# A fused two-block kernel: c_powers ahead of the splits in the state space loop, and the recurrence's norms with positions on the partitions

### Which function is being tuned?

```python
# recurrence: two norms over the 64 channels of a head, at every position
kk = kk / jnp.maximum(jnp.linalg.norm(kk, axis=-1, keepdims=True), 1e-12)
ym = jnp.mean(yf, -1, keepdims=True)
yv = jnp.mean(jnp.square(yf - ym), -1, keepdims=True)
y = (yf - ym) * lax.rsqrt(yv + RWKV_GN_EPS)

# state space model: x[t] = A x[t-1] + B u[t],  y = Re(C x) + d u
y = einsum('bsgp,gcp->bsgc', xs_re, c_re) - einsum('bsgp,gcp->bsgc', xs_im, c_im)
```

### What was edited?

In the state space loop `c4`, the slot copies and the sum move up, each with one weave before or between, and the product with D (`gelu_in`) and three weaves follow; the waits on PE's `y` of the tile before and its `kernel` move along. In the recurrence both norms are summed with the squares as the stationary operand and two columns of `ones_h` as the moving one, which puts positions on the partitions: 4 matmuls of 2 columns instead of one of 512, 8 numbers per partition instead of 512. Maximum, variance, root and reciprocal work on 128x8. DVE then spreads the 8 numbers over 64 columns each (`spread_out`, a copy of 128x512), PE turns that back with 4 transposes (`turn_back`), and DVE's product reads PSUM. The y reciprocal leaves the aside for the generator, and two `next(tail)` change places with weaves.

```diff
@@ rwkv_tensor
-                T.mm(b, ones_h, t1, True, True).then_inc(*PR.step("k_norm", l, j))
+                sums_by_position(T, b, t1).then_inc(*PR.step("k_norm", l, j))
...
                 weave(T, 2)
                 next(tail, None)
+                turn_back(T, t1, VR.after("k_spread", l, j), "kk", "k_inverse", l, j)
                 weave(T, 6)
+                weave(T, 4)
                 next(tail, None)
-                weave(T, 4)
...
+        def sums_by_position(T, b, a):
+            for i in range(QT):
+                m = T.mm(b[:, 2 * i:2 * i + 2], a[:, P * i:P * i + P], ones_h[:, 0:P:RW_N], True, True)
+            return m
+        def turn_back(T, a, ready, reader, name, l, j):
+            b, freed = side.take(VR, reader, l, j)
+            T.wait_ge(freed)
+            T.wait_ge(ready)
+            for i in range(QT):
+                t = T.tr(b[:, P * i:P * i + P], a[:, P * i:P * i + P], ident)
+            t.then_inc(*PR.step(name, l, j))
+        def spread_out(V, o, a):
+            return V.cp(o.rearrange("p (n c) -> p n c", c=RW_N), bc(a, [P, 2 * QT, RW_N], 2))
@@ norm_tensor
+            sums_by_position(T, b, y2).then_inc(*PR.step("spread", l, j))
...
             until(T, "rwgate", l, j)
+            turn_back(T, y2, VR.after("y_spread", l, j), "y_normed", "y_inverse", l, j)
             yield
@@ rwkv_vector
-                V.ts(t1, side.of("norm_floor", l, j), 1e-24, MAX).then_inc(*VR.step("norm_floor", l, j))
+                V.ts(k_root, side.of("norm_floor", l, j)[:, 0:2 * QT], 1e-24, MAX).then_inc(*VR.step("norm_floor", l, j))
                 next(tail, None)
                 weave(V, 2)
+                V.wait_ge(SR.after("k_root", l, j))
+                V.recip(k_root, k_root).then_inc(*VR.step("k_inverse", l, j))
+                V.wait_ge(VR.after("k_inverse", l, j))
+                spread_out(V, t1, k_root).then_inc(*VR.step("k_spread", l, j))
                 V.wait_ge(SR.after("w", l, j))
...
-                V.wait_ge(SR.after("k_root", l, j))
-                V.recip(t1, t1).then_inc(*VR.step())
-                V.wait_ge(VR.last())
-                V.tt(kk, kk, t1, MUL).then_inc(*VR.step("kk", l, j))
+                V.wait_ge(PR.after("k_inverse", l, j))
+                V.tt(kk, kk, side.of("kk", l, j), MUL).then_inc(*VR.step("kk", l, j))
@@ norm_vector
+            V.wait_ge(SR.after("y_root", l, j))
+            V.recip(y_root, y_root).then_inc(*VR.step("y_inverse", l, j))
+            V.wait_ge(VR.after("y_inverse", l, j))
+            spread_out(V, y2, y_root).then_inc(*VR.step("y_spread", l, j))
+            yield
+            until(V, "rwgate", l, j)
+            V.wait_ge(PR.after("y_inverse", l, j))
+            V.tt(yT, yT, side.of("y_normed", l, j), MUL).then_inc(*VR.step("y_normed", l, j))
@@ norm_aside
-            for n in range(QT):
-                V.recip(y2[:, c], y2[:, c]).then_inc(*VR.step("y_inverse", l, j))
-                yield
-            V.tt(yT, yT, y2, MUL).then_inc(*VR.step("y_normed", l, j))
@@ rwkv_scalar, norm_scalar
-                E.act(t1, t1, ACT.Sqrt).then_inc(*SR.step("k_root", l, j))
+                E.act(k_root, k_root, ACT.Sqrt).then_inc(*SR.step("k_root", l, j))
-            E.act(y2, y2, ACT.Sqrt).then_inc(*SR.step("y_root", l, j))
+            E.act(y_root, y_root, ACT.Sqrt).then_inc(*SR.step("y_root", l, j))
@@ ssm_vector, the loop over tiles, behind tmp_p
+                weave(V)
+                    V.tt(c4, bc(C1, m4, 2), over_c(Ar[:, :, gs], J + 1), MUL).then_inc(*VR.step("C", b_))
+                    for part in b_slots:
+                        V.cp(part, bc(bb1[:, gs, :], [P, GB, J // 2, SG], 2)).then_inc(*VR.step("b_slots", b_))
+                weave(V)
+                    V.tt(c4, c4, tp4, ADD).then_inc(*VR.step("C_powers", b_))
...
                 weave(V, 3)
-                    for part in b_slots:
-                        V.cp(part, bc(bb1[:, gs, :], [P, GB, J // 2, SG], 2)).then_inc(*VR.step("b_slots", b_))
-                weave(V, 2)
-                    own(V.tt(c4, bc(C1, m4, 2), over_c(Ar[:, :, gs], J + 1), MUL), "C", b_)
-                    V.tt(c4, c4, tp4, ADD).then_inc(*VR.step("C_powers", b_))
```

More of the change, by code:

```diff
@@ L372, in build @@
         (strictT, strict, inclT, level_all, level1T, reset, low, diff, rw_pos, rw_inv, rw_prev, kk, kx, vv, rr, t1, t2, cum,
-         blocks, tokens, states, ka_rest, rs_q) = views(
+         blocks, tokens, states, ka_rest, rs_q, k_root, y_root) = views(
             ("strictT", P), ("strict", P), ("inclT", C), ("level", 6, P), ("level1T", P), ("reset", NC, C), ("low", S), ("diff", S),
             ("pos", S), ("inv", S), ("prev", S), ("kk", S), ("kx", S), ("vv", S), ("rr", S), ("t1", S), ("t2", S), ("cum", S),
-            ("blocks", 4 * HC, P), ("tokens", 8 * HC, P), ("states", HC, P), ("ka_rest", 4), ("rs_q", S))
+            ("blocks", 4 * HC, P), ("tokens", 8 * HC, P), ("states", HC, P), ("ka_rest", 4), ("rs_q", S), ("k_root", 8), ("y_root", 8))
         abd, bbd, kbd, vbd = (blocks[:, HC * n:HC * n + HC, :] for n in range(4))
@@ L1219, in rwkv_products @@
                 T.held_free = SR.after("y", l, j)
-        def norm_tensor(T, l, j):
[L1222 to L1226, removed]
-                yield
+        def sums_by_position(T, b, a):
[11 more added lines that the diff above has]
+            return V.cp(o.rearrange("p (n c) -> p n c", c=RW_N), bc(a, [P, 2 * QT, RW_N], 2))
+        def norm_tensor(T, l, j):
+            b, freed = side.take(VR, "centre", l, j)
+            T.wait_ge(freed)
+            T.wait_ge(SR.after("y", l, j))
+            T.mm(b, ones_h, yT, True, True).then_inc(*PR.step("centre", l, j))
+            yield
+            b, freed = side.take(VR, "spread", l, j)
+            T.wait_ge(freed)
+            T.wait_ge(SR.after("y_square", l, j))
+            sums_by_position(T, b, y2).then_inc(*PR.step("spread", l, j))
+            yield
             yield
             until(T, "rwgate", l, j)
+            turn_back(T, y2, VR.after("y_spread", l, j), "y_normed", "y_inverse", l, j)
             yield
@@ L1289, in rwkv_vector @@
                 next(tail, None)
-                weave(V, 1)
+                weave(V, 3)
                 next(tail, None)
-                weave(V, 2)
                 for half in range(2):
@@ L1371, in norm_vector @@
             V.wait_ge(PR.after("spread", l, j))
-            V.ts(y2, side.of("spread", l, j), 1.0 / RW_N, MUL, GN_EPS, ADD).then_inc(*VR.step("spread", l, j))
+            V.ts(y_root, side.of("spread", l, j)[:, 0:2 * QT], 1.0 / RW_N, MUL, GN_EPS, ADD).then_inc(*VR.step("spread", l, j))
             yield
+            V.wait_ge(SR.after("y_root", l, j))
+            V.recip(y_root, y_root).then_inc(*VR.step("y_inverse", l, j))
+            V.wait_ge(VR.after("y_inverse", l, j))
+            spread_out(V, y2, y_root).then_inc(*VR.step("y_spread", l, j))
+            yield
+            until(V, "rwgate", l, j)
+            V.wait_ge(PR.after("y_inverse", l, j))
+            V.wait_ge(VR.after("centre", l, j))
+            V.tt(yT, yT, side.of("y_normed", l, j), MUL).then_inc(*VR.step("y_normed", l, j))
             V.aside = chain(V.aside, norm_aside(V, l, j))
             yield
-            until(V, "rwgate", l, j)
-            yield
         def norm_aside(V, l, j):
-            V.wait_ge(SR.after("y_root", l, j))
-            for n in range(QT):
-                c = slice(P * n, P * n + P)
-                V.recip(y2[:, c], y2[:, c]).then_inc(*VR.step("y_inverse", l, j))
-                yield
-            V.wait_ge(VR.after("y_inverse", l, j))
-            V.tt(yT, yT, y2, MUL).then_inc(*VR.step("y_normed", l, j))
-            yield
             V.wait_ge(VR.after("y_normed", l, j))
@@ L2264, in ssm_vector @@
                     V.tt(tp4, bc(C2, m4, 2), over_c(Ai[:, :, gs], J + 1), MUL).then_inc(*VR.step("C2_powers", b_))
+                weave(V)
+                if b_ < NB:
+                    V.wait_ge(GR.after("kernel_zero"))
+                    if b_:
+                        V.wait_ge(PR.after("kernel", b_ - 1, 1))
+                        V.wait_ge(PR.after("y", b_ - 1))
+                    V.wait_ge(VR.after("C1", b_))
+                    V.tt(c4, bc(C1, m4, 2), over_c(Ar[:, :, gs], J + 1), MUL).then_inc(*VR.step("C", b_))
+                    for part in b_slots:
+                        V.cp(part, bc(bb1[:, gs, :], [P, GB, J // 2, SG], 2)).then_inc(*VR.step("b_slots", b_))
+                weave(V)
+                if b_ < NB:
+                    V.wait_ge(VR.after("C", b_))
+                    V.wait_ge(VR.after("C2_powers", b_))
+                    V.tt(c4, c4, tp4, ADD).then_inc(*VR.step("C_powers", b_))
                 if tile >= 0:
```

### Where does the old version spend its time?

The page is one execution under the profiler, slowest core; times in us unless marked ns, Lnnn a source line. Parts: engine busy times, 40 slices in busy tenths (PEclk is TensorE's granted clock), DMA queues, the critical chain, the costliest instruction groups (busy, mean ns, idle before and its releaser), DMA issues.

```text
span 3894.0 us, 45003 instructions
## 1 busy us (share of the span) xinstructions
PE 3748.9 (96%) x18372; PEld 2976.7 (76%) x18372; DVE 1941.2 (50%) x3381; ACT 1371.2 (35%) x2514; POOL 353.7 (9%) x363
## 2 busy tenths in 40 slices
PE   8999999999998999999999998999999999999999
PEld 6878778666786878778666786777878777787887
DVE  5453554433546453554333666557844444544432
ACT  4232332333325232332333433332233444443322
POOL 2211112000221211112000230000000000000000
PEclk9999999999999999999999999999999999999999
DMA  3111112211221111111211223633333333234433
GB/s 144 57 56 49 61 44 66 65 60 49 76 100 65 55 55 55 56 53 60 71 54 44 79 94 123 146 102 109 116 108 107 129 113 104 84 120 153 134 135 116
DMA packets 89742, 337.49 MB, mean 87 GB/s; under 512 B 25664, under 2 KB 26048, under 8 KB 57920
## 3 DMA queue, kind: packets, MB, share of 16 engines
q1 hardware_dynamic: 89536, 334.61, 26.0%
HBM read 303.12 MB, written 31.46 MB: 86 GB/s over the span
## 4 chain that ended last, share of the span: by engine, by line
PE 87%; DVE 8%; ACT 3%; DMA 1%; issue 1%; SPq 0%; ACTq 0%; DVEq 0%
PE bank L151 86%; DVE weights_lo L159 2%; PE bank L154 1%; DVE mix L159 1%; ACT weights_hi L192 1%; DVE t L176 1%; DVE c_powers L159 1%; ACT L192 0%; DVE blocks L167 0%; DMA ld_bc<-in_bc 0%; DVE xlo L159 0%; ACT wide_tmp L192 0%; DVE mix L176 0%; DVE blocks L159 0%; DVE BP L159 0%
## 5 line engine op out<-in xcount | busy, mean ns | idle before, releaser
L151 PE MATMUL bank<-xhi,weights_hi 128*128 128x512 f32 x3072 | 1282.6, 418 | 58.4 <-DVE weights_lo L159 33.6
L159 DVE TENSOR_TENSOR weights_lo<-weights,weights_hi 128x512 fp32r<-128x512 f32 x976 | 694.7, 715 | 1125.7 <-ACT weights_hi L192 1120.7
L151 PE MATMUL bank<-xhi,weights_lo 128*128 128x512 f32 x3072 | 1205.8, 393 | 0.0
L151 PE MATMUL bank<-xlo,weights_hi 128*128 128x512 f32 x3072 | 1201.3, 391 | 0.0
L192 ACT ACTIVATE weights_hi<-weights 128x512 fp32r<-128x512 f32 x976 | 608.9, 627 | 1054.5 <-PE bank L151 1050.8
L151 PEld LDWEIGHTS bank<-xhi,weights_hi 128*128 128x128 f32 x3072 | 581.9, 189 | 195.6 <-issue 49.6
L151 PEld LDWEIGHTS bank<-xhi,weights_lo 128*128 128x128 f32 x3072 | 578.0, 188 | 128.5
L151 PEld LDWEIGHTS bank<-xlo,weights_hi 128*128 128x128 f32 x3072 | 581.5, 189 | 103.0 <-issue 7.7
L151 PEld LDWEIGHTS bank<-mix 128*128 128x128 f32 x1792 | 232.9, 191 | 38.1 <-ACT mix L192 14.5
L151 PE MATMUL bank<-mix 128*128 128x128 f32 x1792 | 237.4, 275 | 12.8 <-ACT mix L192 10.4
L151 PE MATMUL bank<-mix_hi,weights_hi 128*128 128x512 f32 x512 | 205.6, 402 | 8.3 <-DVE mix_lo L159 6.9
(11 more groups left out here) (388 smaller groups left out, 4174.2 us busy)
## 6 DMA issues: line engine op xcount, KB each, us to landing
weights<-in_wide SPq DMA_DIRECT2D x244, 1024.0 KB, 4.9
blocks<-in_narrow SPq DMA_DIRECT2D x20, 512.0 KB, 3.8
spill<-cos SPq DMA_DIRECT2D x36, 256.0 KB, 2.0
spill<-sin SPq DMA_DIRECT2D x36, 256.0 KB, 2.0
head<-spill SPq DMA_DIRECT2D x32, 256.0 KB, 3.8
gate<-spill SPq DMA_DIRECT2D x32, 256.0 KB, 2.7
x_scratch<-mix SPq DMA_DIRECT2D x16, 256.0 KB, 5.5
ld_bc<-in_bc SPq DMA_DIRECT2D x16, 256.0 KB, 3.0
```

The costliest lines, as they stand in the source:

```text
L151: return Nothing() if self.e is None else self.e.matmul(o, lhsT, rhs, start=start, stop=stop)
L159: return Nothing() if self.e is None else self.e.tensor_tensor(o, a, b, op)
```

### How fast was the old version?

| | us |
|---|---|
| median of 3 runs (3898.36 to 3903.43) | 3900.3 |
| the profiled execution | 3895.53 |
| its span in the profile | 3894.0 |
| PE busy (share of the span) | 3748.9 (96%) |
| DVE busy | 1941.2 (50%) |
| ACT busy | 1371.2 (35%) |
| POOL busy | 353.7 (9%) |

### Did it help?

Faster: a run takes 0.93% less time than it did.

The changed kernel takes 3864.23 us (median of 4 runs, 3863.94 to 3865.09) against 3900.51 of the kernel before in the same runs: ratio 0.9907, interval 0.989 to 0.9924. That is 36.3 us less; 31 were forecast. The two profiled executions, which the sum of the prediction was made against, differ by 31.3 us (3895.53 to 3864.22).

What follows compares the result with a forecast made beforehand. PE, busy 96% of the span, bounds the kernel; only its work, idle time or lower clock matter. Loop -22.0 and recurrence -9 make -31 us: 3900.3 - 31 = 3869 us, own range 3860 to 3877, wider range 3853 to 3885.

Steps and rivals of the forecast that it cites:

- Loop, -22: State space loop: PE's waits on `c_powers` go (17.2 us) and with them the lower clock (4.8 us), together 22.0.
- The clock term: State space loop: the lower clock goes from three tiles, 3 x (5.20 - 3.60) = 4.8 us, ends 0 and 4.8.
- Rival 3: State space loop doesn't gain; DVE bounds it and the `c_powers` wait turns into one on `weights_lo`: 3891 us, chance 0.06.
- New waits at the kk turns, 7.05 us per layer: Recurrence: PE waits at each k turn until DVE spreads the roots, 0.8, 3.4, 1.35 and 1.5 us by pair.
- The entry: Latent attention, after the last pair: the turn there adds 0.9 us of wait and 0.43 of work.
- The turn's price: Recurrence on PE: four 128x128 transposes take 0.43 us, 16 turns 6.9; by the skill page 1.1 and 17.6.
- Old waits, all but 1 us of 17.5 per layer: Recurrence: of PE's 17.5 us idle per layer, from the wide work behind `a` to LT, all but 1 goes.
- The cause named for LT's wait: Recurrence, second pair: PE waits until 265.05 for a bank whose reader stood behind the aside's reciprocals, 944 ns each.
- The lower clock, about 1.6 us per layer: Recurrence: if the 3.4 us k wait is followed by the lower clock, each layer pays this, making -7.0.
- a recurrence of -9: Both layers of the recurrence: -10.2 us, or -7.0 with the lower clock, taken as -9; ends -27 and +23.
- rival 1: Recurrence gives nothing: mid-pair waits come from ACT and the turns' waits eat the rest; 3880 us, chance 0.15.
- The prediction's end of -27: Recurrence's best case: no new wait at all, -35.0 + 6.9 + 0.9 = -27 us.

Runs made afterwards that it cites:

- loop_only: Only the state space loop changed, recurrence as in the kernel before: 3872.21 us, 0.9933 of the kernel before.
- k_only: Against the kernel before, only the norm of kk is turned; y's norm and the loop stay as before: 3884.87 us, 0.9973.
- y_only: Against the kernel before, only the norm of y is turned; kk's 3.35 us reciprocals and the loop stay: 3907.31 us, 1.0023.
- k_loop_later: Against k_loop, PE turns kk back one grain (12 wide matmuls, 2.8 us) later: 3849.13 us, 0.9872 of the kernel before.
- k_loop_aside: Against k_loop_later, DVE's aside with the reciprocals of y begins after the four splits behind the blocks: 3842.85 us, 0.9855 of the kernel before.
- rec_only: Only the recurrence changed, state space loop as in the kernel before: 3891.28 us, 0.9982 of the kernel before.
- k_loop: The whole change without its y half (loop changed, kk turned, y's reciprocals kept in the aside): 3861.52 us, 0.9906 of the kernel before.
- both_early: Against the whole change, kk turned back one grain later on PE and y's roots spread right behind the scan on DVE: 3854.46 us, 0.9886.
- after_later: Against the whole change, one edit: kk is turned back one grain later on PE: 3854.40 us, 0.9884 of the kernel before.

### Why was the prediction right, and where it was not?

**Loop, -22.** Right, at -24.2. The wait term was 17.2 and measured 17.3, the first tile kept 0.8 where 1.0 was left. The clock term was 4.8 and the busy time fell by 6.9, of which those 4.8 are the clock and the rest is in part the waits' own. Rival 3 (the wait becomes one on `weights_lo`) fell with loop_only.

**New waits at the kk turns, 7.05 us per layer.** Right: 6.6 (13.2 / 2), with 0.67, 3.27, 1.22 and 1.46 in the four pairs for 0.8, 3.4, 1.35 and 1.5. The entry: 0.73 of idle time for 0.9 (the forecast's own rows give 0.81).

**The turn's price.** 0.39 to 0.43 us, as the row said. The Trainium skill, "TensorE: Matmul & The Clock Gate", Part 4, has 275 ns for one transpose of 128x128, measured on bf16. As the length of one row this trace agrees: the 32 rows `ident,t` last 272 to 446 ns, half of them 273 or less. As a price of each in a run it does not: the rows overlap, and four take 0.43 us and not 1.1.

**Old waits, all but 1 us of 17.5 per layer.** Right in size: 34.9 - 14.4 = 20.5 us of idle time less, and the 14.4 that are left are 13.2 at the turns and 1.2. The windows came out at 24.5, 28.4, 26.4 and 28.1 us, for 25.4, 29.4, 27.5 and 27.1; the fourth is the one whose start is at the lower clock (0.98).

**The cause named for LT's wait.** Half wrong. The prediction put it down to the reciprocals of the aside. k_only, with those in place, has none there but for 0.81 us in the fourth pair; y_only, without them, keeps nearly all the time that PE stands still. With kk's reciprocal short they lie behind the new wait at the turn; only when that wait goes too do they show again (k_loop_later), and then it is enough to move them (k_loop_aside). So the y half was forecast to remove a wait that its other half removes already.

**"The lower clock, about 1.6 us per layer", in a recurrence of -9.** This is the term that was mis-sized. The clock was given 1.2 us in the -9 (the sum without it is -10.2), and only behind the turns of the second pairs. -9 came out at -7.1 in the profiled runs (16.3 less 9.2), and that it came so near is in part luck, since two larger errors cancel. The windows gave 16.3, where the sum has 12.9 (2 x (17.5 - 1.0 - 7.05 - 3.0)) and the listed windows, which leave out the 1.0, have 14.8 (233.6 less twice 109.4). And 7.0 us were lost outside the windows and the entry, up to 6.6 of them to the clock, in places most of which the change doesn't touch; the prediction had nothing there. rec_only alone gave -7.0 (-3 to -11); rival 1, which had the recurrence at 0 to +3, is outside that. (The prediction's end of -27 counts the entry's 0.9 us for one layer only.)

**Nearly the right sum.** 31.3 us between the profiled runs is the forecast's 31: the loop came out 2.2 better and the recurrence 1.9 worse. The medians differ by 5 more because the profiled run of before lay 5 us below its median, as the prediction says.

### What carries over to other kernels?

A wait of some us on PE can cost twice: its length, and slower work right behind it where the clock falls (0.57 behind one of 4.24 us; 1.00 and 0.56 behind two of 3.27); price both, and move the waiting instruction back to where its result is needed before shortening the work that it waits for. Of two edits that remove the same wait, one can be worth nothing beside the other, so time each alone. Steps that stand between splits are as late as PE makes the splits, however little work they are.

### What was not expected of the hardware?

- The clock differs from run to run of one program: `k_loop` took 3854.70 to 3870.38 us at mean clocks of 0.993 to 0.989, and with PE kept at work through its waits 3864.77 to 3867.61 at 0.994 to 0.992.
- Fewer waits on PE did not always mean a higher clock: both_early waits 6.9 us less at the turns of y than after_later and has 0.992 against 0.994.
- A float32 product of 128 columns is two rows of 0.11 us on PE (68 rows for 34 products, 7.6 us), a transpose one.
